# Modulation units of a diffusion step summed through fp32 column strips, and moved to the z stage

### What is the reference?

```python
mod_ctx = silu(c_ctx)[None, :] @ w_mod[l] + b_mod[l]
mod_lat = silu(c) @ w_mod[l] + b_mod[l]
sh1, sc1, g1, sh2, sc2, g2 = jnp.split(mod, 6, axis=-1)
h = rmsnorm(x, norm1_g) * (1 + sc1) + sh1
u, q, k, v, rg, bg = jnp.split(h @ w_in, split_idx, axis=-1)
a = silu(rmsnorm(dwconv(u[..., :C] * sigmoid(u[..., C:])))) @ w_conv_out
b = (silu(rg) * head_norm(retention(q, k, v))) @ w_ret_out
x = x + g1 * ((sigmoid(ga) * a + sigmoid(gb) * b) @ w_out)
h2 = rmsnorm(x, norm2_g) * (1 + sc2) + sh2
x = x + g2 * (relu(h2 @ w_mlp1) ** 2 @ w_mlp2)
```

### What does the change do?

The MB units are no longer weighed on VectorE nor split. TensorE multiplies each as it lies in the ring, as `pair_sums` does: 4 fp32 matmuls of 256 columns against a 32-column strip of the conditioning, added over the 8 units of an f in one PSUM bank. The 8 units of f = 0 stay in their places among the keys. The other 24 stand in the order behind the U units, and TensorE takes three of them behind each of the 8 steps of the z stage. VectorE then copies the 128 x 256 sums, and two fp32 matmuls turn them into columns. The slot's release waits for TensorE in place of VectorE.

```diff
@@ stream_units
+    units += [("MB", f, k) for f in range(1, MF) for k in range(KB)]
     units += [("SV", e) for e in range(4)]
...
-    late = iter([("MB", f, k) for f in range(1, MF) for k in range(KB)])
-    for n in range(16):
-        units += [("BG", n)] + ([next(late)] if n >= KB and n % 2 else [])
+    units += [("BG", n) for n in range(16)]
+    units += [("CO", n) for n in range(KB)]
     for n in range(KB):
-        units += [("CO", n)] + ([next(late)] if n % 2 else [])
-    for n in range(KB):
-        units += [("RO", n, 0), ("RO", n, 1), next(late)]
+        units += [("RO", n, 0), ("RO", n, 1)]
     units += [("WO", n) for n in range(KB)]
-    for n in range(MLP // P):
-        units += [("M1", n)] + ([next(late)] if n % 4 == 1 else [])
+    units += [("M1", n) for n in range(MLP // P)]
@@ sync
-                            sp.wait_ge(macc_ok, 2 * SUMMED_AT[old] + 2)
+                            sp.wait_ge(pe_sums, SUMMED_AT[old] + 1)
@@ vector
-                def weigh(f, k):
...
                 def mod_rows(f):
-                    dve.wait_ge(pe_split, DONE["MS", f, 1])
-                    dve.tensor_copy(rows[0:16, 1, :], ps[0:16, 6, 0:P]).then_inc(mrow_ok, 1)
+                    dve.wait_ge(pe_sums, summed(f))
+                    dve.tensor_copy(flat(rows[:, :, :]), ps[:, mod_bank(f), 0:2 * P]).then_inc(mrow_ok, 1)
...
+                    if k in (2, 5):
+                        mod_rows(k // 3 + 1)
+                    if k in (3, 6):
+                        mod_part(k // 3)
...
+                mod_rows(3)
                 conv_taps(63)
...
                 center_y(0)
+                mod_part(3)
...
-                dve.wait_ge(pe_units, V_DONE)
-                for k in range(4):
-                    weigh(1, k)
@@ tensor
-                def sum_rows(f):
...
+                def mod_sums(f, k):
+                    u = ("MB", f, k)
+                    loaded(pe, u)
+                    if k == 0 and f:
+                        pe.wait_ge(rs_ok, 2)
+                    if k == 0 and f == MF - 1:
+                        pe.wait_ge(mod_ok, 2)
+                    for j in range(CT):
+                        rows_j = slice(j * (P // CT), (j + 1) * (P // CT))
+                        mm = pe.matmul(two(ps[rows_j, mod_bank(f), 0:2 * P]), condz[:, k, :], slot(u)[:, 2 * j:2 * j + 2, :],
+                                       start=(k == 0), stop=(k == KB - 1))
+                    mm.then_inc(pe_sums, 1)
 
                 def mod_columns(f):
-                    pe.matmul(ps[:, 7, 0:16], rows[0:16, 1, :], vec[0:16, V_ID:V_ID + 16],
-                              start=True, stop=True).then_inc(mc_full, 1)
+                    b = mod_bank(f) if f else 7
+                    pe.wait_ge(sel8_ok, CT)
+                    pe.wait_ge(mrow_ok, f + 1)
+                    for x in (0, 1):
+                        mm = pe.matmul(ps[:, b, x * KB:(x + 1) * KB], rows[:, x, :], sel8[:, :, :].rearrange("p j w -> p (j w)"),
+                                       start=True, stop=True)
+                    mm.then_inc(mc_full, 1)
...
-                    elif it[0] == "MS":
-                        sum_rows(0)
+                    elif it[0] == "MB":
+                        mod_sums(*it[1:])
...
+                late_sums = [u for u in SUMMED if u[1]]
                 for k in range(KB):
...
                     mm.then_inc(z_full, 1)
+                    if k in (3, 6):
+                        mod_columns(k // 3)
+                    for u in late_sums[3 * k:3 * k + 3]:
+                        mod_sums(*u[1:])
-                pe.wait_ge(rs_ok, 2)
+                pe.wait_ge(mod_ok, 4)
...
-                    if i == 2:
-                        sum_rows(1)
-                    if i == 3:
-                        mod_columns(1)
```

More of the change, by code:

```diff
@@ L107, in stream_units @@
             units += [("S0", h, x), ("V", h, 2 * x), ("V", h, 2 * x + 1)]
-    late = iter([("MB", f, k) for f in range(1, MF) for k in range(KB)])
-    for n in range(16):
-        units += [("BG", n)] + ([next(late)] if n >= KB and n % 2 else [])
+    units += [("BG", n) for n in range(16)]
+    units += [("CO", n) for n in range(KB)]
     for n in range(KB):
-        units += [("CO", n)] + ([next(late)] if n % 2 else [])
-    for n in range(KB):
-        units += [("RO", n, 0), ("RO", n, 1), next(late)]
+        units += [("RO", n, 0), ("RO", n, 1)]
     units += [("WO", n) for n in range(KB)]
-    for n in range(MLP // P):
-        units += [("M1", n)] + ([next(late)] if n % 4 == 1 else [])
-    assert next(late, None) is None
+    units += [("M1", n) for n in range(MLP // P)]
     return units + [("M2", n, q) for n in range(KB) for q in range(4)]
@@ L133 @@
 M2_UNITS = [u for u in UNITS if u[0] == "M2"]
-SPLIT = [u for u in UNITS if u[0] == "K"] + [("MS", f, w) for f in range(MF - 1) for w in (0, 1)]
-SPLIT += M2_UNITS[:2 * NM2] + [("MS", MF - 1, w) for w in (0, 1)] + M2_UNITS[2 * NM2:]
+SPLIT = [u for u in UNITS if u[0] == "K"] + M2_UNITS
 SPLIT_AT = {u: s for s, u in enumerate(SPLIT)}
@@ L144, in buffers @@
     for u in SPLIT:
-        if u[:2] == ("K", 0) or u[0] == "MS" and u[1]:
-            b = ("K0" if u[0] == "K" else "MS", u[2])
+        if u[:2] == ("K", 0):
+            b = ("K0", u[2])
         elif u[0] == "M2":
@@ L157 @@
 AHEAD = {it: [nxt] for it, nxt in zip([i for i in EARLY if i[0] == "K"], [i for i in EARLY if i[0] == "K"][1:])}
-AHEAD["K", H - 1, 0] += [("MS", 0, 0)]
-AHEAD["SC", H - 2] = [("MS", 0, 1)]
 WHOLE = [u for u in UNITS if u[0] not in ("MA", "K", "MB", "M2", "S0")]
@@ L221, in step_kernel @@
         ones = new("ones", [P])
-        ones_r = new("ones_r", [P], F32R)
         ones_d = new("ones_d", [P])
@@ L229, in step_kernel @@
         condz = new("condz", [KB, P // CT])
-        sel4, bias1 = new("sel4", [2]), new("bias1", [KB])
+        sel4, sel8, bias1 = new("sel4", [2]), new("sel8", [CT, 2]), new("bias1", [KB])
         prow = new("prow", [2, P])
         rows = new("rows", [2, P])
-        onehot = new("onehot", [2 * 16 - 1], F32R)
         mod = new("mod", [48, 2])
@@ L262, in step_kernel @@
         qs = ra.put("qs", [2, KB, P])
-        shi = {1: at("shi1", [KB, P], X, F32R)}
-        slo = {1: at("slo1", [KB, P], X + KB * P * 4, F32R)}
         y = ra.put("y", [16, OWN])
@@ L311, in step_kernel @@
         z = at("z", [KB, H, OWN], Z_)
-        macc = at("macc", [2, KB, P], Z_)
         k0hi = [at(f"k0hi{x}", [KB, P], Z_ + 2 * x * D * 4, F32R) for x in (0, 1)]
         k0lo = [at(f"k0lo{x}", [KB, P], Z_ + (2 * x + 1) * D * 4, F32R) for x in (0, 1)]
-        shi[0], slo[0] = at("shi0", [KB, P], Z_ + 2 * D * 4, F32R), at("slo0", [KB, P], Z_ + 3 * D * 4, F32R)
         GSIZE = (4 * DC + 2 * DC) * 4
@@ L338, in step_kernel @@
         ld_rows = [S(f"ld_rows{t}") for t in range(TT)]
-        init_ok, ones_r_ok = S("init_ok"), S("ones_r_ok")
+        init_ok = S("init_ok")
         cond_sig, cond_ok, condz_ok, sel_add, sel_ok, bias1_ok = [
@@ L347, in step_kernel @@
         w_hi, w_lo, pe_split, pe_units = S("w_hi"), S("w_lo"), S("pe_split"), S("pe_units")
-        macc_ok, mrow_ok, mc_full, mod_ok = S("macc_ok"), S("mrow_ok"), S("mc_full"), S("mod_ok")
+        sel8_ok, pe_sums = S("sel8_ok"), S("pe_sums")
+        mrow_ok, mc_full, mod_ok = S("mrow_ok"), S("mc_full"), S("mod_ok")
         h_aff, h_own, h_hi, h_lo = S("h_aff"), S("h_own"), S("h_hi"), S("h_lo")
@@ L380, in step_kernel, with summed @@
         lat = slice(CTX, T)
-        LAST = DONE["MS", 0, 1]
+        LAST = DONE["K", H - 1, 1]
         V_DONE = USED["V", H - 1, 3]
-        def sums(f, w):
-            return p32[:, :, H - 2 + w, :] if f == 0 else macc[:, w, :, :]
+        mod_bank = lambda f: 7 if f == 2 else 6
+        def summed(f):
+            return SUMMED_AT["MB", f, KB - 1] + 1
         def parts(u):
             kind, n = BUFFER[u]
-            hi, lo = {"MS": (shi, slo), "M2": (m2hi, m2lo), "K0": (k0hi, k0lo), "W": (whi, wlo)}[kind]
+            hi, lo = {"M2": (m2hi, m2lo), "K0": (k0hi, k0lo), "W": (whi, wlo)}[kind]
             return hi[n], lo[n]
@@ L444, in _ @@
                 pool.memset(condz[:, :, :], 0.0).then_inc(init_ok, 1)
-                pool.memset(onehot[:, :].bitcast(F32), 0.0).then_inc(init_ok, 1)
                 pool.wait_ge(ld_rope, 16)
@@ L511, in high @@
                     u = SPLIT[s]
[L512 to L517, removed]
+                    loaded(act, u)
                     if BEFORE[u]:
                         act.wait_ge(pe_split, DONE[BEFORE[u]])
-                    src = sums(*u[1:]) if u[0] == "MS" else slot(u)[:, :, :]
-                    act.activation(parts(u)[0][:, :, :], src, ACT.Copy).then_inc(w_hi, 1)
+                    act.activation(parts(u)[0][:, :, :], slot(u)[:, :, :], ACT.Copy).then_inc(w_hi, 1)
                 def copy_k(h, x):
@@ L541, in _ @@
                 act.activation(lgt[:, 1, :], lgt[:, 0, :], ACT.Exp, scale=-1.0).then_inc(dka, 1)
```

(79 more changed lines are left out.)

### What does the profiler show before the change?

The page is one execution under the profiler, slowest core; times in us unless marked ns, Lnnn a source line. Parts: engine busy times, 40 slices in busy tenths (PEclk is TensorE's granted clock), DMA queues, the critical chain, the costliest instruction groups (busy, mean ns, idle before and its releaser), DMA issues.

```text
span 623.1 us, 10328 instructions; the slowest of 8 cores (610.2 to 623.1 us)
## 1 busy us (share of the span) xinstructions
PE 586.4 (94%) x4298; PEld 563.0 (90%) x4298; DVE 410.6 (66%) x757; ACT 188.9 (30%) x292; POOL 61.1 (10%) x45
## 2 busy tenths in 40 slices
PE   0989989999999999999999999788999999999996
PEld 0868889999999999988899999788897999999996
DVE  4356679868543959999997537566653155668674
ACT  5366653131200531000201238000022311165552
POOL 0000031211202800000007140000000000000000
PEclk9869999999999999999999999999999799999999
DMA  8977945344049899700057898999997489999931
GB/s 243 331 229 211 306 162 155 116 139 163 19 120 285 243 334 315 210 33 1 1 192 256 290 309 277 279 324 333 315 335 238 147 300 320 332 319 341 308 131 39
DMA packets 37919, 140.21 MB, mean 225 GB/s; under 512 B 4208, under 2 KB 4336, under 8 KB 37616
## 3 DMA queue, kind: packets, MB, share of 16 engines
q1 hardware_dynamic: 37872, 139.54, 70.1%
HBM read 138.41 MB, written 1.11 MB: 224 GB/s over the span
## 4 chain that ended last, share of the span: by engine, by line
PE 84%; DMA 11%; ACT 2%; DVE 1%; issue 1%; SPq 1%; DVEq 0%; ACTq 0%
PE ps L1256 39%; PE ps L1248 12%; DMA ring<-w_shared 9%; PE ps L1500 7%; PE ps L1387 7%; PE ps L1502 3%; PE ps L1351 2%; PE ps L1412 2%; DMA xT<-x_t 2%; PE ps L1227 2%; PE ps L1313 2%; PE ps L1293 1%; PE ps L1183 1%; PE ps L1207 1%; PE ps L1234 1%; PE ps L1299 1%
## 5 line engine op out<-in xcount | busy, mean ns | idle before, releaser
L1256 PE MATMUL ps<-hown,ring 128*128 128x144 f32 (+1 forms) x896 | 118.3, 293 | 0.0
L1256 PEld LDWEIGHTS ps<-hown,ring 128*128 128x128 f32 x896 | 116.9, 190 | 0.0
L984 DVE SCALAR_TENSOR_TENSOR conv<-glu,vec,conv 128x192 f32<-128x192 f32 x240 | 81.8, 416 | 0.0
L1256 PEld LDWEIGHTS ps<-h,ring 128*128 128x128 f32 x512 | 65.8, 196 | 3.7 <-issue 2.0
L1256 PE MATMUL ps<-h,ring 128*128 128x144 f32 x512 | 67.4, 295 | 1.5 <-ACT h L688 1.3
L1500 PE MATMUL ps<-hidp,m2hi 128*128 128x288 f32 x256 | 63.4, 341 | 0.9 <-issue 0.9
L745 DVE SCALAR_TENSOR_TENSOR macc<-ring,cond,macc 128x1024 f32<-128x1024 f32 x42 | 51.9, 1280 | 15.8 <-DMA ring<-w_shared 15.6
L1502 PE MATMUL ps<-hidp,m2lo 128*128 128x144 f32 x248 | 57.0, 230 | 0.0
L1500 PEld LDWEIGHTS ps<-hidp,m2hi 128*128 128x128 f32 x256 | 47.8, 189 | 1.1 <-issue 1.1
L729 DVE TENSOR_TENSOR m2lo<-ring,m2hi 128x1024 fp32r<-128x1024 f32 x32 | 37.9, 1222 | 16.0 <-ACT m2hi L521 16.0
L1502 PEld LDWEIGHTS ps<-hidp,m2lo 128*128 128x128 f32 x248 | 47.5, 192 | 0.0
(11 more groups left out here) (228 smaller groups left out, 962.6 us busy)
## 6 DMA issues: line engine op xcount, KB each, us to landing
ring<-w_shared SPq DMA_DIRECT2D x232, 512.0 KB, 7.7
xT<-x_t SPq DMA_DIRECT2D x8, 576.0 KB, 12.0
xraw<-x_rows SPq DMA_DIRECT2D x8, 512.0 KB, 8.9
ring<-w_mine SPq DMA_DIRECT2D x6, 512.0 KB, 5.2
dist<-dist_t SPq DMA_DIRECT2D x1, 2080.0 KB, 14.0
rope<-rope_t SPq DMA_DIRECT2D x1, 1024.0 KB, 17.0
xo<-x_own SPq DMA_DIRECT2D x1, 576.0 KB, 8.3
y_t<-outb SPq DMA_DIRECT2D x2, 288.0 KB, 2.1
```

Of the source, the lines that this page charges most:

```text
L984: dve.scalar_tensor_tensor(grid(conv[:, k, :]), src, w, grid(conv[:, k, :]), ALU.mult, ALU.add).then_inc(cv, 1)
L1256: mm = pe.matmul(out, slot(u)[:, k, :], rhs(k), start=(first and k == 0), stop=(last and k == KB - 1))
```

### How long did it take before?

| | |
|---|---|
| median of 3 runs | 627.91 us (627.15 to 687.1) |
| the profiled execution | 624.84 us |
| its span, slowest core | 623.1 us (cores 610.2 to 623.1) |
| PE busy | 586.4 us, 94% |
| DVE busy | 410.6 us, 66% |
| ACT busy | 188.9 us, 30% |
| DMA read | 138.41 MB, 224 GB/s over the span |
| DVE weighing of MB units (L745, x42) | 51.9 us, 1280 ns each |

### Faster or slower?

New time over old: 0.987, so faster.

| | before | after |
|---|---|---|
| median | 627.53 us | 618.88 us |
| ratio | 1 | 0.987, 95% interval 0.983 to 0.991 |
| the profiled execution | 624.84 us | 618.79 us |
| its slowest core | 623.1 us | 617.0 us |
| DVE busy | 410.6 us | 329.1 us |

The change makes the kernel 8 us faster, with an interval of 6 to 11 us; 4 us were forecast. Now and then one die's granted clock is lower and a run 20 to 60 us longer; the ratio leaves such runs out.

The account below looks back on a forecast made before the run. TensorE was taken to bound the kernel almost everywhere, the DMA behind the values. About 19.5 us off and 15.5 us added made 4 us less, 624 us, range 617 to 630.

Parts of the forecast that it names:

- the DMA bounds the stretch behind the values: Behind the values: in CO the DMA is busy throughout at 321 GB/s, while PE works 12.79 of 14.50 us.
- nearly all its waits go: First BG unit to last WO column step: with DMA near 1.6 us a unit against PE's 1.96, nearly all 16.5 us go.
- What the stretch gives: First BG unit to end of WO, 112.65 us: 16.5 us of two row sums, their columns and ring waits, nearly all saved.
- the means: Between the first BG unit and the end of WO: some 2 us of the 112.65 us, not counted as saved.
- The row sum in M2 with its columns: In M2: the third `sum_rows` with its columns goes, giving 2.2 us.
- Smaller waits about M2's start: About M2's start: smaller waits go, perhaps 1 us.
- The cost in the z stage: z stage: 24 units at 0.5 us add 12 us, plus about 1 us of columns and 1 us for changing over.
- changing over: z stage: about 1 us added, beside the strips and columns.
- 0.21 busy there: z stage: PE is busy for all of it and the DMA for 0.21.
- Among the keys: Among the keys: 8 units cost 4 us and one `sum_rows` of 1.91 us goes, so 1 to 2 us more.
- The rival, that a lone unit takes 0.75 us: Lone unit's strips overlap worse than a pair's matmuls: 32 units cost 8 us more, 632 us; no separate chance given.
- the sum: Whole kernel: about 19.5 us come off and about 15.5 us are added, 4 us less, 624 us.

Follow-up runs that it names:

- run 20: Not a run's label: the words are from "a run 20 to 60 us longer", said of runs where one die's granted clock is lower, which the ratio leaves out.

### Why was the prediction right, and where it was off?

The main cause of the measured gain: TensorE no longer starves behind the values. 24 units of 512 KB left the long stretch in which the DMA was full and TensorE waited, and went into one where the DMA was nearly idle. From the first branch gate to the end of the output projection the profiled core took 112.7 us before and 95.1 us after, 17.7 us less: 13.0 us of waits and of units slowed around them, and 4.7 us of row sums that are no longer needed. In the z stage it paid 13.6 us back for the strips.

- **That the DMA bounds the stretch behind the values, and that nearly all its waits go: right.** With all bytes left in place, the late slots free as soon as their units had landed and the weighing not waiting for them, the stretch still took 107.9 to 109.2 us. The DMA was at 98% and 321 GB/s, TensorE waited 6.0 us and its units took 2.7 us more than at full pace. After the change no wait is left there and 40 units run at 1.96 us each. Where TensorE's granted clock was 0.82 the same bytes cost nothing (677.6 to 681.9 us without them, 675.8 to 681.6 us with them), since a unit then took TensorE 2.36 us.
- **What the stretch gives, forecast at 16.5 us: 17.7 us** on the profiled core. The 1 us more is the means, put at 2 us and measured at 1.0 us. Of the rest, 4.7 us are two row sums and their columns and about 8.7 us what TensorE lost to the bytes. About 4 us more were put down to the ring as well and are something else in the main: 1.5 us of waiting for VectorE to copy the row sums while it weighed a late unit, and 2.0 us of slower units, most of it one fall of the granted clock (0.58 over 4 us, right after TensorE had been busy for only 2.46 of 4 us).
- **The row sum in M2 with its columns, forecast at 2.2 us: 2.3 us. Smaller waits about M2's start, forecast at 1 us: 0.9 us.**
- **The cost in the z stage, forecast at 12 us of strips, 1 us of columns and 1 us for changing over: 13.6 us, and 0.4 us in the values.** The bursts of three units take 1.43 us, eight of them 11.4 us; two column steps 0.7 us, the third 0.4 us among the values; changing over 1.6 us, as the work behind each burst takes 0.20 us more (0.37 in place of 0.17 us for a small matmul). That the total came out at the forecast 14 us is partly luck: the strips were 0.6 us cheaper and the changes 0.6 us dearer. The forecast took the DMA to be 0.21 busy there, from a window that began too early; it was 0.10 busy before and 0.61 after, and slowed nothing: a step of z matmuls took 5.53 to 5.54 us against 5.55.
- **Among the keys, forecast at 1 to 2 us: 1.7 us.** VectorE's 81 us less of busy time brought no gain of its own, as forecast, apart from the late copy named above.
- **The rival, that a lone unit takes 0.75 us: a true price, but not of this kernel.** With the units back in their old places, one at a time, each cost 0.77 us and the kernel took 626.6 to 628.0 us, against 624.2 for the kernel before on that chip. In the change they come in twos and threes, at 0.50 and 0.48 us each. One unit takes 0.57 us, two 1.00 and three 1.43, so each further one adds 0.43 us. The rest is an estimate of the price per change: 0.57 - 0.43 = 0.14 us in the burst, and the 0.20 us that the work behind it takes more. The Trainium skill, TensorEngine Tiling (Array Packing), Key Properties, says that a change of tiling mode drains the engine. These figures agree with a price per change.
- **What was off is the sum: 4 us forecast, 8.2 us measured (5.6 to 10.7).** Between the two profiled executions the terms above add up to 5.1 us, 1 us more than forecast, which is the means. By chance the start took 1.0 us less, which makes the 6.1 us by which the slowest core's span fell. Another 2 us are a mismatch of bases: the terms were summed on an execution of 624.84 us, the fastest of before, but taken off a median of 627.9 us, while the profiled execution after, 618.79 us, lies at its median. What made the other executions of before some 3 us longer was not measured, as only one was traced.
- **What the prediction left out is the spread over the cores.** The time of a run is its slowest core's. Before, the stretch took 107.9 to 112.7 us, 110.1 us on average; after, 95.1 us on all eight. So the average core's span fell by 3.3 us only (617.1 to 613.7), and the slowest core, which had both the longest start and the longest stretch, by 6.1 us. The start's spread (77.2 to 84.7 us before, 77.8 to 83.9 us after) is not touched by the change. Before, it goes with the granted clock between 20 and 60 us: 0.74 on a core that took 84.6 us, 0.91 on the one that took 77.2 us.

Put as strips on TensorE, the late units gain nothing by the move in these two stages. With the strips in the old places z stage and stretch together took 160.9 us, with the strips moved 161.4 us: in the stretch the strips filled the time in which TensorE had waited (it was busy for all of it). The difference between those two kernels, 626.6 to 628.0 us against 618.9 us in other runs, lies mostly in M1, where eight lone units cost 0.77 us each.

What stays open: no run without the late bytes was had at a clock near 0.98, so the 8.7 us rest on the trace of the run in which the late slots come free on landing; no run frees the slots without also letting the weighing run ahead of its loads; and each kernel has one traced execution at that clock, so which cores see a fall of the clock may differ from run to run.

### What carries over to other kernels?

Read DMA share and the slots' releasers by stage, in the stage's exact bounds: a mean of 224 GB/s hid a stage at 32 and one at 321. Before moving loads between two such stages, set what the starved one gives back against what their TensorE work costs in the other: here 17.7 us against 13.6 us on the slowest core. In a ring that frees in order, look for side jobs on an engine that comes to them late. Here they held slots (the DMA stood at 0.39 just before TensorE starved) and made TensorE wait 0.9 to 2.0 us for a small copy behind them. When small work of another array shape is put among large matmuls, put it in bursts. And compare cores: nearly half of the 6.1 us is that the slowest core no longer has waits of its own.

### What did the runs show that had not been expected?

- Column strips take 0.48 us a unit in threes and 0.57 us alone, and either way the work behind them takes 0.20 us more: 0.54 against 0.77 us a unit. In M1, with full units around each, eight lone ones made it about 6 us longer (73.0 to 74.0 us against 66.4 to 68.2).
- The granted clock differed from chip to chip: two chips granted 0.85 to 0.94 in these programs, with the kernel before at 675 and 679 us. On the second of them the change is worth nothing (1.004, interval 0.999 to 1.009). The stretch still fell there, from 116.2 to 120.0 us in the kernel whose late slots come free on landing to 110.5 to 114.6, but the z stage rose from about 53.5 to between 66.9 and 67.8 us. Here a gain from freeing the DMA exists only where TensorE is fast enough to outrun it.
